# Cache copies written as 16 interleaved outer steps in a decoder-layer kernel on eight cores

**Trace summary.** How to read it: one execution, slowest core, us unless ns; L and a number is a source line. 1 busy time by engine, 2 the same in 40 slices (tenths; PEclk the granted TensorE clock), 3 DMA queues, 4 the chain that set the end, 5 groups by cost and what they waited for, 6 DMA issues and landing times.

```text
span 1534.5 us, 22657 instructions; the slowest of 8 cores (1499.8 to 1534.5 us)
## 1 busy us (share of the span) xinstructions
PE 1217.9 (79%) x7248; PEld 610.4 (40%) x7248; DVE 679.8 (44%) x1163; ACT 452.5 (29%) x972; POOL 220.1 (14%) x194
## 2 busy tenths in 40 slices
PE   2629779687781867976917999889999999996994
PEld 1315336345330333542503444444444444442441
DVE  0205234552334223322312446885364464462888
ACT  0101433322336212112201323664313313312442
POOL 3205014032001101110000001431000000000244
PEclk9859669578555888988968999999999999998997
DMA  9993302256452999999494445525779779876212
GB/s 183 161 153 98 62 20 81 83 138 159 92 110 41 154 135 159 131 134 143 86 181 117 130 131 165 178 97 111 109 154 182 126 150 161 160 150 125 82 70 110
DMA packets 60549, 192.27 MB, mean 125 GB/s; under 512 B 5586, under 2 KB 44882, under 8 KB 55444
## 3 DMA queue, kind: packets, MB, share of 16 engines
q0 software_dynamic: 44736, 72.09, 33.3%
q1 hardware_dynamic: 15700, 118.72, 30.1%
HBM read 247.61 MB, written 102.57 MB: 228 GB/s over the span
## 4 chain that ended last, share of the span: by engine, by line
PE 62%; DMA 19%; issue 6%; DVE 5%; ACT 4%; another core or an unknown queue 3%; POOL 2%; DVEq 0%; ACTq 0%; POOLq 0%; SPq 0%
PE ps L716 15%; PE ps L448 15%; PE ps L702 13%; DMA arena<-wcv 7%; PE ps L517 4%; PE ps L546 3%; DMA arena<-wv 3%; DMA arena<-xpt 3%; PE ps L682 3%; DMA arena<-wg 2%; PE ps L652 2%; DMA arena<-wdn 2%; PE ps L490 2%; PE ps L598 2%
## 5 line engine op out<-in xcount | busy, mean ns | idle before, releaser
L448 PE MATMUL ps<-arena 128*128 128x512 bf16 (+2 forms) x1760 | 347.3, 355 | 111.4 <-DMA arena<-wcv 41.0
L448 PEld LDWEIGHTS ps<-arena 128*128 128x128 bf16 x1760 | 158.6, 101 | 286.5 <-issue 142.0
L716 PE MATMUL ps<-arena 128*128 128x512 bf16 x1088 | 241.7, 382 | 15.7 <-DMA arena<-wdn 11.9
L702 PE MATMUL ps<-arena 128*128 128x512 bf16 (+1 forms) x1280 | 243.5, 349 | 1.2 <-ACT arena L896 0.9
L1123 DVE TENSOR_TENSOR arena<-ps,arena 128x512 f32<-128x512 f32 x238 | 162.6, 690 | 51.3 <-PE ps L716 25.6
L702 PEld LDWEIGHTS ps<-arena 128*128 128x128 bf16 x1280 | 115.4, 98 | 124.1 <-issue 5.6
L716 PEld LDWEIGHTS ps<-arena 128*128 128x128 bf16 x1088 | 106.4, 98 | 144.3 <-issue 20.5
L906 ACT ACTIVATE arena<-ps 128x512 f32<-128x512 f32 (+1 forms) x160 | 82.1, 529 | 251.3 <-PE ps L702 251.2
L1111 DVE TENSOR_TENSOR arena<-arena 128x512 bf16<-128x512 f32 (+1 forms) x80 | 52.0, 650 | 152.7 <-ACT arena L906 152.7
L1056 DVE TENSOR_TENSOR arena<-ps,arena 128x512 f32<-128x512 f32 (+1 forms) x80 | 48.4, 611 | 145.4 <-ACT arena L859 115.2
L546 PE MATMUL ps<-arena 128*64 128x128 bf16 x384 | 66.5, 306 | 57.7 <-DVE arena L967 57.3
(11 more groups left out here) (114 smaller groups left out, 1190.3 us busy)
## 6 DMA issues: line engine op xcount, KB each, us to landing
kv512s<-c SPq DMA_DIRECT2D x16, 1008.0 KB, 7.8
kv2048s<-c SPq DMA_DIRECT2D x16, 1008.0 KB, 14.0
arena<-kc POOLq DMA_DIRECT2D x16, 832.0 KB, 24.1
arena<-vc POOLq DMA_DIRECT2D x16, 832.0 KB, 24.9
arena<-xm SPq DMA_DIRECT2D x17, 512.0 KB, 5.4
y<-arena SPq DMA_DIRECT2D x17, 512.0 KB, 2.7
arena<-wup POOLq DMA_DIRECT2D x8, 1024.0 KB, 23.8
arena<-wdn POOLq DMA_DIRECT2D x8, 1024.0 KB, 26.4
```

The lines of the kernel that those rows point to most:

```text
L448: m = pe.matmul(ps[B.bank(key)][:, 0:n], w[:, kc, :], xsrc[:, kc, tok], start=(kc == 0), stop=(kc == KC - 1))
L702: m = pe.matmul(ps[B.bank(x)][:, 0:n], wup_t[G % 2][:, kc, fi * 128:(fi + 1) * 128], x1B[bi][:, kc, :], start=(kc == 0), stop=(kc == KC - 1))
L716: m = pe.matmul(ps[B.bank(key)][:, :], hid[G % 2][bi][:, fi, tt % 4 * 128:tt % 4 * 128 + 128], wdn_t[G % 2][:, fi, hf * 512:(hf + 1) * 512 ...
```

**Starting point.**

| | us |
|---|---|
| median of three runs | 1531.3 |
| the three runs | 1521.95, 1531.3, 1534.64 |
| span of the profiled execution, slowest core (3) | 1534.5 |
| its own time, that of the nearest run | 1534.64 |
| spans of the eight cores | 1499.8 to 1534.5 |
| TensorE busy, matmuls (share) | 1217.9 (79%) |
| copies' queue q1, share of 16 DMA engines | 30.1% |
| weights' queue q0, share of 16 DMA engines | 33.3% |

**Computes.**

```python
def dilated_attn_sample(q, k, v, kv_prev, dil, window):
    n, t_len, h, e = q.shape
    w = kv_prev.shape[1]
    kv_all = jnp.concatenate([kv_prev.astype(k.dtype), jnp.stack([k, v], axis=2)], axis=1)
    ...
    new_kv = kv_all[:, -min(window, w + t_len):]
    return o, lse, new_kv

def decoder_layer(x, pos, conv_prev, kv_prev, ...):
    z = jnp.einsum('btd,dn->btn', x, w_in)
    # short convolution; dilated attention of three windows (128, 512, 2048), also over the caches
    ...
    mixed = gates[..., :D_MODEL] * (yc @ w_conv_out) + gates[..., D_MODEL:] * (ya @ w_attn_out)
    x1 = layer_norm(ALPHA * x + mixed @ w_o, ln1_g, ln1_b)
    hid = jnp.square(jax.nn.relu(x1 @ w_up))
    x2 = layer_norm(ALPHA * x1 + hid @ w_down, ln2_g, ln2_b)
    return x2, conv_state, kv_new
```

**Modification.** Each copy is now described as 16 outer steps. A step takes every sixteenth element of the piece, and an element is at most 1,280 float32 values long: 5 KB in 3 elements for 120 rows, 4.6 KB in 14 for 504 rows, 4.35 KB in 15 for 510 rows. Before, a piece was one contiguous range, 63 KB of it for each of 16 engines. The pieces of the largest cache are four of 510 rows, where they were three of 512 and one of 504.

```diff
+def _comb(ap, rows):
+    k = 1
+    while rows * 32 % k or rows * 32 // k > 1280:
+        k += 1
+    return ap.rearrange("r c -> (r c)").rearrange("(i o e) -> o i e", i=k, o=16)
...
-            rows = min(W - 8, 512)
+            rows = {120: 120, 504: 504, 2040: 510}[W - 8]
...
-                    COPIES.append((kvs_o[g][n, r0:r0 + nr, :], caches[g][n, 8 + r0:8 + r0 + nr, :]))
+                    COPIES.append((_comb(kvs_o[g][n, r0:r0 + nr, :], nr), _comb(caches[g][n, 8 + r0:8 + r0 + nr, :], nr)))
```

**Estimate beforehand.** The prediction took TensorE, not the copies, to bound the kernel where the change acts. Removing the 11.9 us wdn wait gains 7 to 12 us, limited by core 1; 7 us off the median gives 1524 us, range 1500 to 1542 us.

**After the run.** The kernel now needs 1.3% less time.

The kernel after takes 1512.31 us (median) beside 1531.3 us before: a ratio of 0.9869, with a 95% interval of 0.9837 to 0.99. It is 1.3% faster. The ratio compares fast runs alone, without those in which the cores of a die ran longer at a lower granted clock, so it is not exactly that of the two medians. In the profiled execution the cores now span 1494.5 to 1511.1 us, and core 0 ends last.

The account below looks back on a forecast made before the run.

Parts of the forecast that it names:

- The direction and the mechanism: At the last wdn load: engines alternating between queues delay weights behind long copy pieces; 4.35 KB pieces save 7 to 12 us.
- The wait for wdn: End of the MLP, slowest core: TensorE's 11.9 us standstill for the last down-projection weight goes, 1534.5 to about 1522.6 us.
- The size of a turn: At the last wdn load: one copy packet takes 2.17 us, one weight packet 1.02 us; with short pieces, a copy turn 0.3 us.
- The 28.7 us of the prediction: Last wdn load before the change: nine alternating turns, 9 x (1.02 + 2.17) us, matching the landing time seen.
- The step that failed: Elsewhere in the kernel: waits on long runs of loads sharing the queues with few copies do not change; no gain there.
- The sum: Whole kernel: gain 7 to 12 us at most, 7 taken since core 1 at 1527.2 us then ends last; median 1524 us.
- The way to a slower time: MLP stage: short pieces at twice the engine cost per byte make weights late, near 1560 us; slower by over 1%: 0.15.

**Why the kernel became faster, and what the prediction had of it.**

The main cause: the DMA engines take elements from the copies' queue and from the weights' queue one for one, so with elements of 4.35 KB instead of 64 KB the copies of the caches no longer go ahead of weights that TensorE waits for. Where both queues had work, 250 packets of weights passed beside 249 of copies with elements of 4.35 KB, and 142 beside 140 with elements of 32 KB. TensorE's longest wait in the gates, for the gate weights wg of the third group, fell from 37.4 to 28.0 us (mean of the cores), and its wait for the last down-projection weight wdn, up to 11.9 us on four of the eight cores, is gone. Short elements without interleaving brought the same (ratio 0.9875, wait 27.1 us); interleaving with elements of 32 KB brought nothing (ratio 0.9974, wait 37.4 us); the new pieces of 510 rows alone brought nothing (1533.42 us in one run, beside 1531.7 us before).

**The direction and the mechanism held, the size did not.** The prediction said that the copies matter only through the weights they delay, and that an engine which alternates between the queues gives the weights more with short elements. Both came out. It said that the gain is 7 to 12 us at most; 19.0 us were measured.

**The wait for wdn.** It was to vanish, and did, on every core. On the slowest core of before, core 3, it had cost more than its 11.9 us: the MLP took 460.8 us there and 444.4 to 446.3 us on the cores without the wait, so 14.5 to 16.4 us hung on it. The clock accounts for most of the rest or all of it. Windows view of the kernel before, core 3, from the wait on (window, length, busy us of each engine, granted clock, DMA share, GB/s):

```profile
1397.20:1409.20 12.00, 0.16 (x1) 0.01 (x1) 0.86 (x2) 0.00 (x0) 0.00 (x0) 0.67 0.81 211
1409.22:1412.79 3.57, 3.57 (x9) 1.28 (x10) 0.69 (x1) 0.00 (x0) 0.00 (x0) 0.50 0.02 5
1412.79:1417.37 4.58, 4.58 (x17) 1.81 (x16) 2.88 (x5) 0.81 (x2) 0.00 (x0) 0.77 0.00 0
1417.37:1420.83 3.46, 3.46 (x18) 1.57 (x16) 2.08 (x3) 1.23 (x2) 0.00 (x0) 1.00 0.00 0
```

The chain of waits of that time has the matmuls (start, us, what):

```profile
1409.22 3.57 PE ps L716 x8
1412.79 4.58 PE ps L702 x16
1417.37 3.45 PE ps L716 x16
```

After TensorE had stood still, its granted clock was 0.50, the level of 1.2 GHz, and eight matmuls took 3.57 us; the next 16 took 4.58 us at 0.77, and the 16 behind them 3.45 us at 1.00. That is 1.8 and 1.1 us more than at full clock, which makes 14.9 us with the wait. The prediction counted 11.9.

**The size of a turn.** In the 36 us around the last load of wdn the prediction found 128 packets in the copies' queue, took them as elements of 32 KB and 2.17 us each, and let nine of them pass with the nine packets of the load. Half of these packets were short ones; the elements were of 64 KB and took 0.482 x 36 x 16 / 64 = 4.3 us. The load had eight elements of 8 KB on an engine. The first of the four copies ran ahead of them, and they started 6.0 us after the issue; the other three ran among them. DMA view of the kernel before, core 3, 1384.9 to 1408.5 us:

```profile
q1 hardware_dynamic: 112, 3.15, 54.7%
q0 software_dynamic: 144, 1.05, 38.9%
```

These are 12.9 us for the copies and 9.2 us for the load; with the 6.0 us ahead of them that makes 28.1 of the 30.0 us seen. The 28.7 us of the prediction were near it by luck: they are close to all the time that both queues held an engine in the 36 us, (0.482 + 0.255) x 36 = 26.5 us, and that sum is the same for any order of the packets. After, the load was to take 12 us; it took 10.8 us on core 1, 11.5 us on core 3 and 17.2 us on core 0. Of the 6.4 us between cores 0 and 1, the load's own packets make 2.9: they held the engines for 0.225 x 36 = 8.1 us on core 0 and for 0.080 x 65 = 5.2 us on core 1. Why they took longer, and the rest, is not explained. TensorE had 18 us of work to bridge, so all three sufficed.

**The step that failed** is the sentence that waits on long runs of loads which share the queues with few copies do not change. Beside it stood only that the bytes moved stay as they are. They do, nearly: over 69 us of the gates the copies' queue held 39.3% of the engines of the slowest core before and after. But the copies need not pass first. Up to the end of the load that TensorE waits for, the third group's wg, an engine has 32 weight elements, eight each of wo (the output projection), wup and wdn (the MLP's first up- and down-projection) and wg, and four short packets. Passing one for one, they let all four copies go ahead whose elements are of 64 KB or 32 KB, four or eight on an engine; with 4.35 KB they let about 36 x 4.35 KB = 157 KB of each engine's share go ahead, 2.4 copies' worth. This is an estimate from the packet counts. With the four copies left out that go out at the first two gate groups, the wait fell by 23.5 us to 13.9 us, 5.9 us a copy; the change took 9.4 us off it, 1.6 copies, and so leaves 2.4. The prediction put this term at zero, and it holds for all eight cores, where the wait for wdn holds for four.

**The sum.** 7 us were forecast, because core 1 at 1527.2 us was to end last after the slowest was relieved, unless it had a similar wait. The median fell by 19.0 us: core 1 too had a wait for wdn, of 5.0 us, and every core gained in the gates. Between the profiled executions the slowest core went from 1534.5 to 1511.1 us, 16.4 us of it in the MLP and 7.5 us in the gates. The measured time lies inside the range of 1500 to 1542 us, but a gain of over 1% had been given a chance of only 0.27; the forecast was short by the gates, by core 1's own wait and by the clock behind the wait.

**The way to a slower time**, short pieces at twice the engines' time per byte, did not come: from 1100 to 1370 us the copies' queue of the slowest core moved 33.43 MB with 60.4% of the engines before, and 32.49 MB with 50.8% after.

**What to carry to other kernels.**

Where bulk traffic that nobody waits for shares the DMA engines with loads on the path, look at how long its elements are beside those of the loads, and cut them shorter: the bytes are the same, but what lands first is not. Look for it wherever a wait ends with a load while a copy is in flight, also where the queues are full and the sum of the work seems to settle the time. Halving the elements once more, to 2.2 KB, took another 5.8 us off the wait in the gates, in one run of 1506.12 us; no run went shorter, and all of this is for copies from HBM to HBM. When you work out a transfer's element size from packet counts, take the short packets out first: here they were half of the copies' packets.

**What the runs showed of the hardware.**

- The DMA engines take elements from two queues one for one, not by bytes. Packets of weights beside packets of copies, where both queues had work: 142 beside 140 with copy elements of 32 KB, 250 beside 249 with 4.35 KB, 233 beside 235 with 2.2 KB. The wait for the weights was 37.4 us beside copies in elements of 64 KB and of 32 KB, 28.0 us with 4.35 KB, 22.2 us with 2.2 KB and 13.9 us without the copies. The Trainium skill, "DMA: Bandwidth & Descriptors", section "Queues, rings and completion order", says that each engine takes turns between the queues that have work, a whole packet of typically 9 to 17 descriptors (orders to move a run of bytes) at a time. The runs agree that the queues take turns, but here a turn was shorter: in the kernel before, one weight element of 0.62 us passed behind a long element of the copies before the copies' queue had its next turn.
- Copies from HBM to HBM cost the engines no more time per byte in short elements. On the slowest core, from 1100 to 1370 us, one engine moved 33.43 MB / 16 in 0.604 x 270 us, or 12.8 GB/s, with 64 KB; 32.49 MB / 16 in 0.508 x 270 us, or 14.8 GB/s, with 4.35 KB. These times include what the other queue and the other cores did to them meanwhile.
- Regions 64 KB apart (512 rows) were no slower than 63.75 KB apart (510 rows): 1531.7 us, and 1533.42 us in one run.
- After TensorE had stood still for 11.9 us, its granted clock was 0.50 for 3.57 us and 0.77 over the next 4.58 us, before it was 1.00 again. This cost 3.0 us beyond the wait.
